# Dense gates ahead of an item's activations, with stage ends that need no meeting

## The edit

In the stages U1 to U3 TensorE takes the dense gates of a group ahead of the activations of an item. VectorE adds the halves, weighs, builds the one-hot tiles of the group after the next, and then splits; two groups of one-hot tiles are built ahead of the loop. At the end of such a stage the last weighing, and the high and low halves of the first weighed item (`high`, `low_c`, `half_high`, `half_low`), come before the last addition of halves; the three meetings go, and the first item of a V stage starts with banks 4 to 7, with explicit waits ahead of banks 0 to 3. Moved function bodies and calls that only gain an argument are left out of the diff.

```diff
         def outputs(i, s, q, first, last):
...
             fresh = range(8) if q == 0 else range(4) if q <= HALVED else (2, 3)
-            for b in range(8):
+            for b in (4, 5, 6, 7, 0, 1, 2, 3) if first and q < HALVED else range(8):
+                if first and q < HALVED and b == 0:
+                    pe.wait_ge(sums_done, QTR * (q + 1) + 2)
+                    pe.wait_ge(gate_used, STEPS * (q + 1) + 2)
...
                 if j == 1:
                     if first and k == 1:
                         pe.wait_ge(flushed, 4 * HALVED + 2)
+                    if first and k == 0:
+                        pe.wait_ge(sums_done, QTR * (HALVED + 1) + 2)
                     dense(i + 4 * k, s, PARTS - 1, 2 * k)
                 pe.wait_ge(c_lo_done, 8 * i + (c_first[HALVED] + 32 * k + 2 * s + j + 1))
                 for t in (1, 0):
+                    if first and k + j + t == 0:
+                        pe.wait_ge(gate_used, STEPS * (HALVED + 1) + 2)
...
         with pe.Fori(0, LOOPS) as i:
             for s in range(RAW):
+                dense(i, s, 0)
                 activations(i, s, 1)
-                dense(i, s, 0)
-        st.meet()
         for q in range(PARTS):
...
                 pe.wait_ge(flushed, 4 * q + 2)
                 with pe.Fori(0, LOOPS) as i:
                     for s in range(RAW):
+                        dense(i, s, q + 1)
                         activations(i, s, q + 2)
-                        dense(i, s, q + 1)
-                st.meet()
...
         def u_part(q):
...
                 if s < RAW - 1 or q == 0:
                     u_split(LOOPS - 1, s, q)
+                if s == RAW - 1 and q > 0:
+                    act.wait_ge(gate_used, STEPS * q + 2)
+                    if q - 1 == HALVED:
+                        half_high(0, 0, 0, 0)
+                    else:
+                        high(0, 0, q - 1)
                 activate(LOOPS - 1, s, q)
...
         def weave(q, g):
 
             def step(i, s, last=False):
-                more = not (last and s == RAW - 1)
-                if more:
-                    hots(i + (s + 1) // RAW, (s + 1) % RAW, g)
-                    u_split(i, s, q)
-                elif g == HALVED:
-                    hots(0, 0, g + 1)
+                if last and s == RAW - 1:
+                    weigh(i, s, g)
+                    if g == HALVED:
+                        half_low(0, 0, 0, 0)
+                        hots(0, 0, g + 1)
+                    else:
+                        low_c(0, 0, g)
+                    add_halves(i, s, q)
+                    return
                 add_halves(i, s, q)
                 weigh(i, s, g)
+                if not last or s < RAW - 2:
+                    hots(i + (s + 2) // RAW, (s + 2) % RAW, g)
+                u_split(i, s, q)
 
             hots(0, 0, g)
+            hots(0, 1, g)
             with dve.Fori(0, LOOPS - 1) as i:
...
         weave(1, 0)
-        st.meet()
...
                 split(LOOPS - 1 + v_first[q] // 4 + 1, 1, 2048)
                 weave(q + 2, q + 1)
-                st.meet()
```

More of the change, by code:

```diff
@@ L1948, in u_split, with high, half_high @@
             split(i + (u_first[q] // 4 + (s + 2) // 4), (s + 2) % 4, 2048)
+        def high(i, s, q):
+            if not isinstance(i, int) or 4 * i + s >= 2 or q > HALVED and s == 1:
+                act.wait_ge(item_used, 4 * i + (v_first[q] + s - 1))
+            act.activation(c_hi[:, s % 2], CTS[q % 2][:, bass.ds(4 * i + s, 1)].rearrange("p a t -> p (a t)"),
+                           ACT.Copy).then_inc(c_hi_done, 1)
+        def half_high(i, s, k, j):
+            if j == 0:
+                act.wait_ge(c_used, 4 * i + (16 * k + s))
+            elif not isinstance(i, int) or 16 * k + 4 * i + s > 0:
+                act.wait_ge(item_used, 4 * i + (v_first[HALVED] + 16 * k + s))
+            act.activation(c_hi[:, j], CTS[HALVED % 2][:, bass.ds(8 * i + (2 * s + j), 1)].rearrange("p a t -> p (a t)"),
+                           ACT.Copy).then_inc(c_hi_done, 1)
         def u_part(q):
@@ L1958, in u_part @@
                     u_split(LOOPS - 1, s, q)
-                activate(LOOPS - 1, s, q)
[L1961 to L1966, removed]
+                if s == RAW - 1 and q > 0:
[4 more added lines that the diff above has]
+                        high(0, 0, q - 1)
+                activate(LOOPS - 1, s, q)
         LOOPS = QTR // RAW
@@ L2004, in _ @@
             if q == HALVED:
-                half_high(0, 0, 0, 0)
                 for k in range(2):
@@ L2016, in _ @@
                 act.wait_ge(c_used, QTR)
-            high(0, 0, q)
             if q > HALVED:
+                high(0, 0, q)
                 split(v_first[q] // 4, 1, 2048)
@@ L2893, in add_halves, with half_low, low_c @@
                               ps[:, s % 2, :].rearrange("p (n t) -> p t n", n=2), AX, ALU.add).then_inc(sums_done, 1)
+        def half_low(i, s, k, j):
+            dve.wait_ge(c_hi_done, 8 * i + (c_first[HALVED] + 32 * k + 2 * s + j + 1))
+            dve.tensor_tensor(c_lo[:, j], CTS[HALVED % 2][:, bass.ds(8 * i + (2 * s + j), 1)].rearrange("p a t -> p (a t)"),
+                              c_hi[:, j].bitcast(F32), ALU.subtract).then_inc(c_lo_done, 1)
+        def low_c(i, s, q):
+            dve.wait_ge(c_hi_done, 4 * i + (c_first[q] + s + 1))
+            dve.tensor_tensor(c_lo[:, s % 2], CTS[q % 2][:, bass.ds(4 * i + s, 1)].rearrange("p a t -> p (a t)"),
+                              c_hi[:, s % 2].bitcast(F32), ALU.subtract).then_inc(c_lo_done, 1)
         def weave(q, g):
             def step(i, s, last=False):
-                more = not (last and s == RAW - 1)
-                if more:
-                    hots(i + (s + 1) // RAW, (s + 1) % RAW, g)
-                    u_split(i, s, q)
-                elif g == HALVED:
-                    hots(0, 0, g + 1)
+                if last and s == RAW - 1:
[7 more added lines that the diff above has]
+                    return
                 add_halves(i, s, q)
                 weigh(i, s, g)
+                if not last or s < RAW - 2:
+                    hots(i + (s + 2) // RAW, (s + 2) % RAW, g)
+                u_split(i, s, q)
             hots(0, 0, g)
+            hots(0, 1, g)
             with dve.Fori(0, LOOPS - 1) as i:
@@ L2923, in _ @@
         weave(1, 0)
[L2924 to L2929, removed]
         def half_step(i, s, k, end=False):
@@ L2953, in _ @@
         for q in range(PARTS):
[L2954 to L2958, removed]
             def v_step(i, s, last):
                 if not (last and s == 3):
-                    low_c(i + (s + 1) // 4, (s + 1) % 4)
+                    low_c(i + (s + 1) // 4, (s + 1) % 4, q)
                 if not (last and (s >= 2 and q == PARTS - 1 or s == 3)):
@@ L2966, in _ @@
             if q == HALVED:
-                half_low(0, 0, 0, 0)
                 for k in range(2):
@@ L2977, in _ @@
                 continue
-            low_c(0, 0)
+            if q > HALVED:
+                low_c(0, 0, q)
             if q < HALVED:
```

## The computation

```python
def peer_ffn(h, w_pq, sub_keys_1, sub_keys_2, w_u, w_v):
    ...
    experts = e1 * PEER_KEYS + e2
    gates = jax.nn.softmax(sc, axis=-1).astype(h.dtype)
    ...
    def expert_block(args):
        hb, ib, gb = args
        u = jnp.take(w_u, ib, axis=0)
        a = jnp.einsum('td,tkd->tk', hb, u)
        c = gb * jax.nn.gelu(a)
        vv = jnp.take(w_v, ib, axis=0)
        return jnp.einsum('tk,tkd->td', c, vv)
```

## The kernel as it stood

| | |
|---|---|
| time, median of 3 runs | 3191.1 us (3190.98 to 3193.24) |
| profiled execution, its own time | 3190.46 us |
| its span | 3188.7 us |
| TensorE matmuls busy | 3054.4 us (96%) |
| VectorE busy | 2111.0 us (66%) |
| ScalarE busy | 1369.0 us (43%) |
| DMA | 535.48 MB, mean 168 GB/s |
| mean granted TensorE clock | 0.985 |

### One profiled run, no edit

One profiled execution on the slowest core, in us unless ns is written; L12 is line 12 of the kernel. 1 busy time (PEld: TensorE's weight loads), 2 busy tenths in 40 slices (PEclk: granted clock), 3 DMA queues, 4 the chain that ended last, 5 costly groups with the idle time before them and its releaser, 6 DMA issues. The chain is left out here.

```text
span 3188.7 us, 47064 instructions
## 1 busy us (share of the span) xinstructions
PE 3054.4 (96%) x18562; PEld 2613.7 (82%) x18562; DVE 2111.0 (66%) x2725; ACT 1369.0 (43%) x1523; POOL 5.3 (0%) x8
## 2 busy tenths in 40 slices
PE   7999889899998999999999899999999999999998
PEld 6878777788876888787899888888888888877887
DVE  4646775656676545655578888645886468888745
ACT  4544454444434443445444444443333433344434
POOL 0000000000000000000000000000000000000000
PEclk9999999999998999999999999999999999999999
DMA  6555534245452455344444544455445554444553
GB/s 247 183 186 185 177 125 167 80 162 181 157 184 97 172 179 197 132 180 140 152 164 175 182 140 165 170 189 193 164 165 174 195 185 165 164 158 159 192 191 144
DMA packets 84985, 535.48 MB, mean 168 GB/s; under 512 B 9992, under 2 KB 13696, under 8 KB 27264
## 3 DMA queue, kind: packets, MB, share of 16 engines
q1 hardware_dynamic: 77248, 522.03, 46.9%
q10 hardware_dynamic: 7616, 11.78, 1.1%
HBM read 530.57 MB, written 3.15 MB: 167 GB/s over the span
## 5 line engine op out<-in xcount | busy, mean ns | idle before, releaser
L2074 DVE TENSOR_TENSOR w_lo<-raw,w_hi 128x2048 fp32r<-128x2048 f32 (+2 forms) x500 | 1130.1, 2261 | 907.4 <-ACT w_hi L1387 902.8
L1387 ACT ACTIVATE w_hi<-raw 128x2048 fp32r<-128x2048 f32 (+2 forms) x500 | 944.9, 1890 | 1094.7 <-PE ps L767 413.5
L765 PE MATMUL ps<-w_hi,hT 128*128 128x512 f32 (+3 forms) x1344 | 523.2, 389 | 28.3 <-DVE w_lo L2074 27.7
L767 PE MATMUL ps<-w_hi,hT 128*128 128x512 f32 (+3 forms) x1344 | 514.9, 383 | 0.0
L766 PE MATMUL ps<-w_lo,hT 128*128 128x512 f32 (+3 forms) x1344 | 514.8, 383 | 0.0
L1226 PE MATMUL ps<-hT,w_hi 128*128 128x512 f32 x1536 | 492.3, 402 | 1.6 <-DVEq L2914 0.8
L1230 PEld LDWEIGHTS ps<-hT,w_lo 128*128 128x128 f32 x1536 | 289.6, 189 | 68.5
L765 PEld LDWEIGHTS ps<-w_hi,hT 128*128 128x128 f32 x1344 | 255.3, 190 | 79.7 <-DVE w_lo L2074 23.5
L1266 PE MATMUL ps<-w_hi,c_hi 128*128 128x512 f32 x768 | 299.6, 390 | 3.8 <-DVE c_lo L2957 3.8
L1230 PE MATMUL ps<-hT,w_lo 128*128 128x256 f32 x1536 | 302.8, 279 | 0.0
L1268 PE MATMUL ps<-w_hi,c_lo 128*128 128x512 f32 x768 | 299.5, 390 | 0.0
(11 more groups left out here) (280 smaller groups left out, 4114.3 us busy)
## 6 DMA issues: line engine op xcount, KB each, us to landing
raw<-in_w_u_t SPq DMA_DIRECT2D x128, 1024.0 KB, 4.7
raw<-in_w_v SPq DMA_DIRECT2D x128, 1024.0 KB, 5.3
raw<-in_w_in_2.0 SPq DMA_DIRECT2D x32, 1024.0 KB, 4.7
raw<-in_odd_w.0 SPq DMA_DIRECT2D x20, 1024.0 KB, 4.7
raw<-in_even_w.3608 SPq DMA_DIRECT2D x16, 1024.0 KB, 4.9
raw<-in_w_out.0 SPq DMA_DIRECT2D x16, 1024.0 KB, 4.9
raw<-in_w_out.1 SPq DMA_DIRECT2D x16, 1024.0 KB, 4.9
raw<-in_w_out_2.0 SPq DMA_DIRECT2D x16, 1024.0 KB, 4.7
```

What stands on the lines that cost most here:

```text
L765: pe.matmul(o, hi, wh, start=(j + k == 0), stop=False)
L767: mm = pe.matmul(o, lo, wh, start=False, stop=(j == 3 and k == 3))
L1387: act.activation(w_hi[:, s % 2, 0:size], raw[:, s, 0:size], ACT.Copy).then_inc(hi_done, 1)
L2074: dve.tensor_tensor(w_lo[:, s % 2, 0:size], raw[:, s, 0:size], w_hi[:, s % 2, 0:size].bitcast(F32), ALU.subtract).then_inc(lo_done, 1)
```

## Forecast, written ahead of the run

TensorE was taken to bound all three stages; 21 us lost at the starts (4.8 + 2 x 8.2), less 9 gained at the ends, was put at about 11 us slower, or 3202 us, range 3194 to 3207.

## Measured

The kernel needs nearly the same time, 0.33% more.

The changed kernel takes 3202.25 us (median of 7 runs, 3199.47 to 3203.84) against 3191.10 us before: a ratio of 1.0033, 95% interval 1.0023 to 1.0042. It is slower by 11 us. The profiled execution has a span of 3200.8 us against 3188.7.

The account below looks back on a forecast made before the run.

Parts of the forecast that it names:

- Nothing moves the one-hot tiles earlier: Starts of U1 to U3: dense matmuls wait for VectorE's first one-hot tiles, 4.8 us, then 6.3 us in each later stage.
- TensorE restarts slowly: Starts of U2 and U3: matmuls after the idle time run slowly, as after the stage-end gaps, costing 1.6 to 2.5 us each.
- the 21 of the sum: Total loss at the three stage starts, idling and slow restarts together: 4.8 + 2 x 8.2, or 21 us.
- The ends give back 8 to 10 us: Stage ends: waits for c_lo and slow matmuls go, about 3.4 us at the first two, two or three at the halved part.
- No wait inside a stage: Inside the stages: trace shows TensorE's matmuls back to back, 6.25 us an item, so gains come only at the stage ends.
- its other side: Joints of the 96 items: fewer weight-load bubbles save 0.15 us each, giving 3188 us; no chance of its own stated.

## Review

### Why the prediction was right

The prediction was 3202 us, 11 us slower than before; the measured time is 3202.25 us. **The main cause is the start of the three U stages.** There the dense matmuls now come first and need one-hot tiles, which VectorE builds only after its other work (in U2 and U3 the flush of four banks and a weight split, in U1 the preparation of the gates). With the activations put ahead of the dense gates in the first two items of each stage, and nothing else altered, the changed kernel took 3183.05 instead of 3202.25 us.

- *Nothing moves the one-hot tiles earlier, so TensorE idles 4.8 us more in the first stage and 6.3 us more in the second and third.* Right: the waits are 5.73, 6.71 and 6.71 us; less the 0.84, 0.36 and 0.36 us that the starts had cost already, 17.6 us. Building the first tiles of U2 and U3 in the V stage ahead, where VectorE had the time, brought the kernel to 3185.4 us with the dense gates still first: the lateness of the tiles costs, and not the order as such.
- *TensorE restarts slowly, another 1.6 to 2.5 us for each of U2 and U3.* Right in kind, too much in size. The first dense group lies 8.73 and 7.61 us ahead of the second, where the later ones lie 6.27 apart, so 2.46 and 1.34 us are lost behind the waits. But these two starts had cost 0.69 us each before: TensorE came to its first dense group 6.35 us after the first activations, instead of 5.66 in a later item, and 0.52 of that stand in the trace as a wait for the issue of the instruction. That goes, so 1.77 and 0.65 us are new. In U1 the slow matmuls were there before too, and are 0.8 us fewer now (1.66 us instead of 2.44). The three starts together cost 17.6 + 1.77 + 0.65 - 0.8 = 19.2 us, against the 21 of the sum; with the activations first in two items 19.2 us went, too.
- *The ends give back 8 to 10 us: 3.4 at each of the first two, the rest at the halved part.* This is the term that was mis-sized most: the three ends gave about 5 us (19.2 - 10.7 = 8.5, of which 3.4 lie inside the stages, see the next item). The first end gave 2.9 us, nearly what was counted: a wait of 1.78 us and 1.5 us of slow matmuls, less a new wait of 0.34 us. The second had the same wait, 1.77 us, but no slow matmuls behind it (granted clock 1.00, against 0.56 at the first); the prediction took over the price of the first. This end gave 1.4 us. At the third end, at the halved part, the first output waits no more, where it had waited 2.97 us; but waits of 0.23 and 1.95 us turn up behind it, the second at the next item, whose `c_lo` VectorE makes only after more one-hot tiles and a weight split. Slow matmuls came behind the long wait both times: twelve took 4.40 us before (2800.96 to 2805.36) and 4.42 us after the change (2819.38 to 2823.80), where twelve without a wait took 2.75 (2810.66 to 2813.41). That end gave 0.8 us. With the old ends and meetings put back the kernel took 3209.6 us, 7.4 more; its waits at the ends are 0.9 us longer in sum than those of the kernel before, and eight matmuls behind its second end are slow (another 1.6 us), which leaves about 5.
- *No wait inside a stage, so the new order can win only at the ends.* This step failed, by 3.4 us. The trace's list of waits had none, but the distances of the dense groups did: before, every fourth one, at the turn of the loop, was 6.42 to 6.48 instead of 6.27 us; after the change all behind the first of a stage are 6.27 or 6.28. The prediction named a gain at the joints as its other side, of 0.15 us in each of 96 items, but it comes only at 21 turns of the loop.

So the mechanism was right and the exact figure was luck. The terms as put on record come to 21 - 9 = 12 us, not 11. Measured, the starts cost 2 us less than that, the ends gave some 4 us less, and 3.4 us came from the turns, which had been put at nothing: 19.2 - 5.1 - 3.4 = 10.7 us.

This is how the turn of the loop looks in the kernel before, and the same places in the changed kernel:

```profile
1860.51 0.77 PE L1253 MATMUL ps<-work 128*128 128x32 bf16 x24
1861.28 0.72 PE L1226 MATMUL ps<-hT,w_hi 128*128 128x512 f32 x2
...
1866.96 0.77 PE L1253 MATMUL ps<-work 128*128 128x32 bf16 x24
1867.58 0.71 PE L1226 MATMUL ps<-hT,w_hi 128*128 128x512 f32 x2
```

```profile
1860.37 0.77 PE L1253 MATMUL ps<-work 128*128 128x32 bf16 x24
1860.98 0.71 PE L1226 MATMUL ps<-hT,w_hi 128*128 128x512 f32 x2
...
1866.64 0.77 PE L1253 MATMUL ps<-work 128*128 128x32 bf16 x24
1867.25 0.71 PE L1226 MATMUL ps<-hT,w_hi 128*128 128x512 f32 x2
```

Before, the activations follow the dense group after 0.77 us at the turn and after 0.62 us elsewhere; after the change, after 0.61 us everywhere, since the turn now lies behind the activations of every fourth item. With TensorE's order alone put back, the 6.42 to 6.48 us came back at every fourth group, so it is this order that decides. Why the turn costs nothing behind the long matmuls is not shown.

The ends without meetings, the other bank order and VectorE's order, taken together, gain nothing without TensorE's order: with that put back to activations first, and all else as changed, the kernel took 3191.5 us, as before, and the first output waited 1.51 us. With the last dense gates ahead of the last activations it waits no more, since VectorE and ScalarE weigh and make `c_hi` and `c_lo` while those activations run.

### What to carry to other kernels

Before an instruction is moved to the head of a loop, see what it needs in the first round: an order that costs nothing in the steady state can expose its producer's whole queue at the start of every stage. Here two cures were measured, activations first in the first two items (3183 us) and the first tiles built in the idle time of the stage before (3185 us with one start of three left as it was). Taking the meetings away gained little while the chain of data behind them was nearly as long: with TensorE's old order the wait at the first end went from 1.78 to 1.51 us only. And a wait's follow-up cost is read at each wait by itself, not taken over from a like one: two waits of 1.8 us in the same kernel differed by 1.5 us in what came behind them.

### What the runs showed of the hardware

- A short wait can leave TensorE at half its clock, and its length alone does not tell whether it will. In the kernel before, nine matmuls took 3.62 us behind a wait of 1.78 us, at a granted clock of 0.56; behind a wait of 1.77 us one stage later the same nine took 2.16 us, at 1.00. At the halved part a wait of 1.95 us was followed by slow matmuls in the changed kernel (0.62), and one of 1.96 us was not (1.00) with two items of each stage turned round. Waits of 1.59 us were followed by slow matmuls with one item turned round (0.61 at the first of them), the three of 1.51 us with TensorE's order undone were not (1.00). With the old ends put back, five matmuls behind the second end's wait of 2.38 us ran at 1.00, and only the eight behind them at 0.50. After the two waits of 6.71 us in the changed kernel, the slow matmuls cost 2.46 us in U2 and 1.34 in U3. So about 1.5 us of slow matmuls behind a short wait are a risk, not a fixed price.
- The starts of 512-column matmuls lie 0.43 us apart in these slow stretches, at the level of 1.2 GHz, and 0.23 us elsewhere, at 2.4 GHz. The Trainium skill (TensorE: Matmul & The Clock Gate, "Wait — 56ns, not 53.3ns?") gives 426.7 ns and 215.7 ns between matmuls of 512 columns at 1.2 and 2.4 GHz; the two distances in this trace, 0.43 and 0.23 us, are near them.
- The turn of a loop on TensorE costs 0.15 us behind 24 matmuls of 32 columns, and nothing that can be seen behind the long matmuls of an item. The Trainium skill (Advanced Engine Details and Errata, Control Flow Timing) gives a compare-and-branch about 108 ns; the trace has only the turn as a whole, at 0.15 us, and only behind the short matmuls.
